# Value pages of the sample attention issued by GpSimd instead of SyncE

**Profile.** How to read it: one execution, slowest core, us unless ns; L and a number is a source line. 1 busy time by engine, 2 the same in 40 slices (tenths; PEclk the granted TensorE clock), 3 DMA queues, 4 the chain that set the end, 5 groups by cost and what they waited for, 6 DMA issues and landing times.

```text
span 3067.5 us, 58077 instructions
## 1 busy us (share of the span) xinstructions
PE 2943.2 (96%) x23629; PEld 2771.1 (90%) x23629; DVE 1726.5 (56%) x2255; ACT 924.0 (30%) x1306; POOL 369.9 (12%) x153
## 2 busy tenths in 40 slices
PE   7999999999999998999799999999999999999998
PEld 5998479999867776999799999999999999999997
DVE  4566359689644444114877777777777743333234
ACT  4222212111144444112433333333333331112122
POOL 4333323333200000332000000000000000000000
PEclk8999999999999999999899999999999999999999
DMA  6322223333399999532223233332323263434322
GB/s 212 82 68 69 84 77 105 102 101 87 99 325 385 389 374 342 179 97 75 83 98 126 97 109 106 102 114 96 125 97 117 97 197 101 119 91 119 90 82 84
DMA packets 399866, 421.92 MB, mean 138 GB/s; under 512 B 12008, under 2 KB 351321, under 8 KB 397201
## 3 DMA queue, kind: packets, MB, share of 16 engines
q1 hardware_dynamic: 385221, 407.89, 40.8%
q10 hardware_dynamic: 12436, 7.62, 0.8%
q0 software_dynamic: 2048, 4.20, 0.5%
HBM read 384.83 MB, written 35.06 MB: 137 GB/s over the span
## 4 chain that ended last, share of the span: by engine, by line
PE 80%; DVE 3%; ACT 2%; issue 1%; DMA 1%; SPq 0%; DVEq 0%; ACTq 0%
PE PS L1247 31%; PE PS L811 20%; PE PS L1275 18%; PE PS L1071 3%; PE PS L1098 2%; PE PS L1132 2%; ACT kT L1462 1%; PE PS L1092 1%; PE PS L1059 1%; PE PS L1038 1%; DVE MC L2184 0%; PE PS L1112 0%; PE PS L1156 0%; DVE X L2159 0%; DVE xn L1757 0%
## 5 line engine op out<-in xcount | busy, mean ns | idle before, releaser
L1247 PE MATMUL PS<-MC,hl 128*128 128x288 f32 x7392 | 991.1, 296 | 23.1 <-DVE MC L2184 10.1
L1247 PEld LDWEIGHTS PS<-MC,hl 128*128 128x128 f32 x7392 | 989.7, 190 | 24.4 <-issue 14.7
L1275 PE MATMUL PS<-GHL,w2hl 128*128 128x288 f32 x4224 | 564.4, 296 | 3.6 <-DVE GHL L2256 3.6
L1275 PEld LDWEIGHTS PS<-GHL,w2hl 128*128 128x128 f32 x4224 | 563.3, 189 | 4.5 <-DVE GHL L2256 4.5
L811 PE MATMUL PS<-HH,wh 128*128 128x288 f32 (+1 forms) x2112 | 463.7, 301 | 15.2 <-DVE HL L1767 4.5
L811 PE MATMUL PS<-HH,wl 128*128 128x288 f32 (+1 forms) x2112 | 455.1, 297 | 0.0
L811 PE MATMUL PS<-HL,wh 128*128 128x288 f32 (+1 forms) x2112 | 454.9, 297 | 0.0
L1573 ACT ACTIVATE hl<-fraw 128x1024 fp32r<-128x1024 f32 x264 | 280.0, 1061 | 483.5 <-PE PS L1247 350.9
L2085 DVE TENSOR_TENSOR hl<-fraw,hl 128x1024 fp32r<-128x1024 f32 x264 | 330.7, 1253 | 124.7 <-ACT hl L1573 120.6
L729 POOL TENSOR_TENSOR wl<-raw,wh 128x2048 fp32r<-128x2048 f32 x66 | 304.1, 4608 | 615.2 <-ACT wh L1301 601.0
L811 PEld LDWEIGHTS PS<-HH,wh 128*128 128x128 f32 (+1 forms) x2112 | 340.4, 189 | 26.2 <-issue 9.7
(11 more groups left out here) (199 smaller groups left out, 2285.1 us busy)
## 6 DMA issues: line engine op xcount, KB each, us to landing
kpage<-in_cache_k SPq DMA_DIRECT2D x128, 512.0 KB, 6.4
vpage<-in_cache_v SPq DMA_DIRECT2D x128, 512.0 KB, 6.0
raw<-in_w_in SPq DMA_DIRECT2D x50, 1024.0 KB, 5.5
fraw<-in_w_gate SPq DMA_DIRECT2D x22, 2048.0 KB, 8.0
fraw<-in_w_up SPq DMA_DIRECT2D x22, 2048.0 KB, 8.0
w2raw<-in_w_down SPq DMA_DIRECT2D x64, 704.0 KB, 4.8
raw<-in_w_out SPq DMA_DIRECT2D x16, 1024.0 KB, 5.8
h_keep<-sg SPq DMA_DIRECT2D x22, 576.0 KB, 2.8
```

The lines of the kernel that those rows point to most:

```text
L1247: last = nc.tensor.matmul(out, weights[:, w, k * P:(k + 1) * P], MC[i][:, h, k, :], start=(i in (0, 1, 3, 4) and k == 0 and w + h == 0), s ...
L1275: last = nc.tensor.matmul(pair(t)[:, n, :], w2hl[t % 2][:, w, f * P:(f + 1) * P], GHL[q % 2][:, h, f, n * HALF:(n + 1) * HALF], start=(f = ...
```

**Starting point.**

- time, median of 3: 3068.86 us (3067.49 to 3069.86)
- profiled execution: time / span: 3069.16 / 3067.5 us
- mean granted TensorE clock: 0.983
- PE busy over the span: 2943.2 us (96%)
- GpSimd (POOL) busy over the span: 369.9 us (12%)
- kpage, SyncE's queue: number, size, issue to landing: 128, 512 KB, 6.4 us
- vpage, SyncE's queue: number, size, issue to landing: 128, 512 KB, 6.0 us
- q0 software_dynamic, whole span: 2048 packets, 4.20 MB
- q1 hardware_dynamic, whole span: 385221 packets, 407.89 MB

**Task.**

```
phys = page_table[bi, pidx // PAGE_SIZE]
off = pidx % PAGE_SIZE
kg = jnp.where(in_past, cache_k[layer, phys, off], k[bi, nidx])
vg = jnp.where(in_past, cache_v[layer, phys, off], v[bi, nidx])
...
s = jnp.einsum('bqhd,bqkhd->bqhk', q, kg) * (HEAD_DIM ** -0.5)
s = jnp.where(valid[:, :, None, :], s, NEG)
p = jax.nn.softmax(s, axis=-1)
out = jnp.einsum('bqhk,bqkhd->bqhd', p, vg)
```

**Patch.** The function `v_page` moves, with its wait and its read of the page table, from SyncE's program to GpSimd's. GpSimd issues pages 0 to 117 right after it cleared `pt`, each as soon as its place is free, then makes `pool_wl`, and then issues the last ten pages. SyncE keeps the keys, the prompt's values, `dback` and the weights, in the old order and with the old waits.

```
@@ block.sync
-            def v_page(p):
-                if p >= VRING:
-                    sp.wait_ge(v_used, p - VRING + 1)
-                pg = sp.value_load(pages[0:1, p:p + 1], min_val=0, max_val=n_phys - 1)
-                sp.dma_start(vpage[value_slot(p)][:, :], cache_v[0, bass.ds(pg, 1)].rearrange("o p h d -> p (o h d)")
-                             ).then_inc(v_in[value_slot(p)], 16)
...
                 if g % NCH == 3 and g // NCH + 1 < NH:
                     prompt_values(g // NCH + 1)
-                p = 2 * (g - NCH - 1)
-                if p >= 0:
-                    v_page(p)
-                    v_page(p + 1)
@@ block.gpsimd
             nc.gpsimd.memset(pt[:, :, :, :], 0.0).then_inc(zeroed, 1)
+            def v_page(p):
+                if p >= VRING:
+                    pool.wait_ge(v_used, p - VRING + 1)
+                pg = pool.value_load(pages[0:1, p:p + 1], min_val=0, max_val=n_phys - 1)
+                pool.dma_start(vpage[value_slot(p)][:, :], cache_v[0, bass.ds(pg, 1)].rearrange("o p h d -> p (o h d)")
+                               ).then_inc(v_in[value_slot(p)], 16)
+
+            for p in range(DB * NPG - NPG + VRING):
+                v_page(p)
             pool.wait_ge(high_ready, S_POOL + 1)
             pool.wait_ge(k_scored, N_SCORE * DB)
             nc.gpsimd.tensor_tensor(pool_wl[:, :], raw[:, 0, :], pool_wh[:, :].bitcast(F32),
                                     ALU.subtract).then_inc(low_ready, 1)
+            for p in range(DB * NPG - NPG + VRING, DB * NPG):
+                v_page(p)
             pool.wait_ge(v_used, DB * NPG - 4)
             low(S_OUT, 1)
```

**Effect.** About level: a run takes 0.26% more time than it did.

| | before | after |
|---|---|---|
| median of 10 runs | 3069.71 us (3067.22 to 3072.58) | 3077.2 us (3074.18 to 3082.3) |
| ratio after / before | | 1.0026, 95% interval 1.0016 to 1.0036 |
| profiled execution: time / span | 3069.16 / 3067.5 us | 3082.3 / 3080.6 us |
| PE busy | 2943.2 us | 2946.4 us |
| vpage: issue to landing, median and longest | 6.0, 9.5 us | 6.9, 17.0 us |

The change makes the kernel slower: the medians lie 7.5 us apart, and the ratio is 1.0026. The profiled execution is the slowest of the ten, 5.1 us above their median, so its trace shows the loss somewhat large. In the later runs some executions of several kernels, the one before among them, took some 15 us less than the rest (3052 to 3063 us); they widen those intervals, so medians stand beside them.

The account below looks back on a forecast made before the run. TensorE was taken to bound the sample attention, with the DMA engines close behind. The terms were summed to -2 to +6 us, likeliest +2, for a forecast of 3071 us, range 3063 to 3085.

Parts of the forecast that it names:

- the likeliest case: Whole kernel: no change, within 0.2%, at chance 0.53; faster 0.17, slower 0.30.
- the sum: Whole kernel: all terms together give -2 to +6 us, likeliest +2.
- the gain of 5 to 9 us for the earlier weights: Attention tail: w_out's 1 MB sent earlier removes most of 7.4 us page waits and part of 3 us clock cost.
- the long middle: Middle of the sample attention: the ring stays six places, almost no page waits to remove, 0 us.
- the early burst: Start of the sample attention: GpSimd's early issue of six pages beside the first keys adds 0 to 1 us.
- the subtraction in GpSimd's order: Attention tail: page 118, issued behind the pool_wl subtraction, lands near 1217 instead of in time for 1214.08, +3 us.
- The burst of six pages: Attention tail: six pages following page 118 beside a 1 MB weight tile add another 0 to 3 us.
- The strongest way to slower: Sample attention: software-queue value pages cost DMA engines 5% more time over some 330 us, giving 3086 us; no separate chance.

**Why the prediction was right or wrong.**

**The range held, partly by luck; the likeliest case and the sum did not.** I gave 3071 us (3063 to 3085) and no change as likeliest; the time was 3077.2 us, 7.5 us more than before and a ratio of 1.0026, just outside the 0.2% that I had called no change. My sum had ended at -2 to +6 us, so 7.5 lies outside it; it is inside the range because that reached to 3085, near the 3086 us of a costlier software queue, which didn't show. The sum didn't follow from its terms either. With the gain of 5 to 9 us for the earlier weights they give -6 to +2 us, and without it +3 to +7.

The main cause of the measured outcome is that the move changed *when* pages are asked for at the two ends of the attention. In the profiled executions the stage from the first key-page matmul to the last value-page matmul went from 401.8 to 412.8 us: 5.1 us in its head (to the first value-page matmul, 55.5 us before), 0.1 us in the 300 behind it, 5.8 us in its tail (from the last key-page matmul, 44.7 us before). With three moments put back (first six pages, the place of a subtraction, the weight tiles), and all 128 pages still by GpSimd, the stage took 402.9 us. The whole kernel then took 3072.3 us, still 3.2 above the kernel before beside it, so the moments explain the stage but not all of the 7.5 us.

**Right: nothing to gain or lose in the long middle.** I had read 7.4 us of page waits in the whole stage and put the middle at 0. It measured 301.6 us before and 301.7 after. The ring of six places sets how early a page can be asked for, whoever asks.

**Mis-sized: the early burst.** The prediction put GpSimd's request for six pages beside the first keys at 0 to 1 us. It cost 5.1 us in the profiled execution. The first steps have no value matmuls, so they consume key pages fast: the DMA engines were already 0.94 busy from 850 to 860 us, and went to 1.03 at 410 GB/s. Key pages landed after 10.7 instead of 4.7 us. With only those six pages held back, the time to the first value matmul returned from 60.6 to 55.7 us (55.5 before). With only those six asked for early, by SyncE's own queue, it was 58.5 us. So much of it is the volume at that moment. The page "DMA: Bandwidth & Descriptors" of the Trainium skill, section "Issuing engines are not separate DMA queues", says that DMAs started by any engine run on the same 16 DMA engines and interleave; the later key pages in either queue agree with it.

**Right in mechanism, at the upper end in size: the subtraction in GpSimd's order.** The prediction had page 118 asked for behind the subtraction of the pooling weights, landing near 1217 instead of in time for 1214, at +3 us and 0 to 3 more. Counted from the last key-page matmul, its matmuls began after 23.2 us in the kernel before (1214.08 - 1190.9) and after 26.5 us with the change (1222.36 - 1195.9), so the +3 was 3.3. But the gap became 5.8 us one step on, where the matmuls of pages 120 and 121 began 28.4 us after the last key-page matmul before and 34.2 us after it now. Page 119 was waited for another 0.57 us, and the pooling matmuls between the two steps took 5.1 us (1224.97 to 1230.06) against 3.4 (1215.92 to 1219.31): TensorE had been busy only 2.07 of the 5 us from 1220 us on, and from 1225 us the granted clock was 0.62, where it had been 0.90 in the kernel before. The burst of six pages, to which I had given those 0 to 3 us, wasn't tried apart. With four pages more ahead of the subtraction, and nothing else changed, the tail fell from 50.5 to 45.9 us (44.7 before).

**Wrong: a gain from the earlier weight tile.** I expected most of the 7.4 us of page waits to go, and part of what the low clock cost, because the output-projection tile was out of the pages' way sooner. (The 7.4 us count weight loads too; the matmuls waited 5.25 us, in two waits and not four.) It isn't out of the way. Asked for at 1196.6 us, 0.4 us behind the pooling tile of 1 MB in the same queue and beside the value pages in another, the tile took 20.5 us to land, and ScalarE waited 1.9 us for it. Before, it was asked for 8.8 us behind the pooling tile and landed after 9.5 us. For pages 112 to 117 TensorE's matmuls still waited 4.25 us (0.91 + 2.17 + 0.65 + 0.30 + 0.22), against 5.25 before (1.25 + 4.00), so 1 us came of the hoped gain. Asking for the weight tiles as late as before, and nothing else changed, shortened the tail by 1.2 us. The section "Queues, rings and completion order" of the Trainium skill's page "DMA: Bandwidth & Descriptors" says that each DMA engine takes turns between queues packet by packet. The tile's 20.5 us beside six pages agree.

**The strongest way to slower didn't happen.** I had feared that pages by the software queue cost the DMA engines more per byte and would give 3086 us. Over 900 to 1180 us the engines moved 380 GB/s after and 381 before, both near a share of 1, and the middle kept its time. A page landed later, 6.9 against 6.0 us, and it cost nothing where the ring left slack. The Trainium skill's page "DMA: Bandwidth & Descriptors", section "Specifications", gives about 1 us to the first byte on GpSimd's path and about 0.6 us on SyncE's. The landings agree with it in direction.

**Open.** With the first six pages late and the last ten back in SyncE's queue, but the weight tiles still early, the tail kept 3.9 us of its loss. TensorE waited 8.20 us there for pages 112 to 117, the last six that GpSimd asked for, and for none of SyncE's. Those six landed after 6.9 to 11.8 us, beside the weight tile and SyncE's first pages; which of the two delays them was not tried apart.

How the 7.5 us split between the ends rests on single traces. The intervals of the single corrections (medians 6.0 us above the kernel before with the first six pages late, 5.8 with four more pages ahead of the subtraction, 4.5 with the weight tiles late) overlap with that of the change, and the head cost 2.6, 4.3 and 5.1 us in three traces. Of the 3.2 us that stay with all three put back, the trace shows 1.1 in the stage and 1.1 right behind it, where the first 24 matmuls took 5.9 us against 4.8 at a lower granted clock. Whether the second queue costs them was not settled.

**What to carry to other kernels.**

A transfer issued "as soon as there is a place" isn't free where the DMA engines are near a share of 1: ask what it will overtake. Before a stream of loads is moved to an engine with little to do, look at what that engine waits for and computes between two of the loads; here moving four pages ahead of one 4.5 us subtraction, which itself waited 2.6 us, took 4.6 us off the tail, more than any effect of the queue that a run showed. Splitting a stream over two queues also gives up the order in which the bytes are served.

**What the runs showed of the hardware that I had not expected.**

- Two queues at a saturated moment: key pages landed after 10.7 us with the value burst in a second queue, and after 7.3 us with nearly the same burst in the same queue as the keys (4.7 us with no burst). Two more traces with the burst in a second queue give 10.2 and 10.6 us. DMA engines moved 410 and 409 GB/s from 850 to 860 us, so the rate doesn't explain the difference; that the order of service does is an inference, as the six pages also went out at slightly other times.
- A 1 MB weight tile took 20.5 us to land right behind another 1 MB tile, while six pages of the other queue came by; in SyncE's one queue, in program order with the pages, it took 9.5 us.
- In the tail the matmuls of one page began 3.3 us late, and those of the next step 5.8 us late: behind waits of 3.93 and 0.57 us the pooling matmuls between them took 5.1 us instead of 3.4, at a granted clock of 0.62 instead of 0.90.
